# Block 0 of a hybrid mixer layer projected weight slice by weight slice, the retention step reordered

### What is the reference?

```python
mod = silu(c) @ ada_w + ada_b            # shift_m, scale_m, gate_m, shift_f, scale_f, gate_f
h = x * (1 + scale_m) + shift_m          # x: [2048, 1024] on each core
z = h @ w_in                             # [1024, 3584]: cg, xin, bg, q, k, v, g of 512 columns each
u = cg * xin                             # short convolution over 3 tokens
y_conv = bg * (w[0] * u[t-2] + w[1] * u[t-1] + w[2] * u[t])
q, k = rotary(q), rotary(k) * 128 ** -0.5      # 4 heads of 128
# retention in chunks of 128 tokens: decayed causal scores within a chunk,
# and a state [128, 128] per head that goes from chunk to chunk
r = head_groupnorm(retention(q, k, v))
mix = concat(y_conv, silu(g) * r) @ w_out
x1 = layernorm(alpha * x + gate_m * mix)
h2 = x1 * (1 + scale_f) + shift_f
out = layernorm(alpha * x1 + gate_f * ((silu(h2 @ w_gate) * (h2 @ w_up)) @ w_down))
```

### What was edited?

The first block's q, k, v and g are no longer made tile by tile: each of the slices 3 to 6 is multiplied with all four tiles when it has landed, and block 1's x is transposed right after. The loop then has steps 1 to 15, of which the first three have no projection; the convolutions are spread at one a step. The state product goes to PSUM bank 6, ahead of the retention output in the same bank, and no longer to bank 5; the transposes of y go to bank 5. The rotary tables lose their decay (768 columns for four tiles instead of 1536 for each), and the decay is put on v and on the epsilon of the head norm. Eight of the x1 transposes move to step 15, and three gate/up steps stand among what was steps 16 and 17. The order of the small loads changes, and some SBUF places. Cut to its core:

```diff
--- before.py
+++ after.py
+    for n in range(1, 12):
+        if n in (2, 3, 4, 5):
+            x(n, 2, (0, 2, 5, 6)[n - 2], (2, 5, 6, 8)[n - 2])
+        if n in (8, 9):
+            x(n, 3, 4 * (n - 8), 4 * (n - 7))
+        first, last = (n + 3, n + 4) if n < 10 else (13, 15) if n == 10 else (15, 16)
+        for i in range(first, last):
+            conv(n, i // 4, i % 4)
+        if n <= 8:
+            F[n].insert(len(F[n]) - 1, ("ada", n - 1))
...
-    F[16] += [("h2", g) for g in range(8)]
+    o = F[15]
+    F[15] = [o[0], ("h2", 0), ("h2", 1), o[1], ("h2", 2), ("h2", 3), o[2], ("h2", 4), ("h2", 5), o[3], ("h2", 6), ("h2", 7)]
     out(16, 8)
+    out(17, 9)
     F[17] += [("h2", g) for g in range(8, 16)]
-    out(17, 9)
...
+    for fi in range(3):
+        loads.append((0, fi))
+        gu(0, fi, 0)
+    for fi in range(3):
+        gu(0, fi, 1, fi)
+        P.append(("aff", fi))
+        P.append(("out", 10 + fi))
...
+    rope_d = din("rope", [NB, 128, 768])
...
+    adal = [adab[0], A.alloc([8, 512], BF16, at=Y0 - 8192)]
...
+    qk_t = [A.alloc([1024], BF16, at=Y0 + 16384 + 2048 * i) for i in range(4)] + [qk_tm[n % 2] for n in range(4, NT)]
+    v_t = [A.alloc([512], BF16, at=G0 + 8192 + 1024 * i) for i in range(4)] + [v_tm[n % 2] for n in range(4, NT)]
+    sg_t = [A.alloc([512], F32, at=Y0 + 24576 + 2048 * i) for i in range(4)] + [sg[n % 2] for n in range(4, NT)]
...
+            e.wait_ge(d_win[3], 16)
+            for t in range(4):
+                e.wait_ge(s["dve_u"], t + 1)
+                proj_first(t, 0, 4 + t).then_inc(s["pe_qk"], 1)
+            e.wait_ge(d_win[4], 16)
+            for t in range(4):
+                e.wait_ge(s["dve_yc"], t + 1)
+                proj_first(t, 1, t).then_inc(s["pe_qk"], 1)
+            e.wait_ge(d_win[5], 16)
+            for t in range(4):
+                e.wait_ge(s["dve_rb"], t + 1)
+                proj_first(t, 2, 4 + t).then_inc(s["pe_vg"], 1)
+            e.wait_ge(d_win[6], 16)
+            for t in range(4):
+                e.wait_ge(s["dve_rb"], 4 + t + 1)
+                proj_first(t, 3, t).then_inc(s["pe_vg"], 1)
+            e.wait_ge(s["d_x"], 128)
+            for dc in range(8):
+                if dc < 4:
+                    e.wait_ge(s["act_v"], dc + 1)
+                else:
+                    e.wait_ge(s["act_sg"], dc - 3)
+                x_group(dc, (dc + 4) % 8)
...
+            def transpose_qk(n):
+                e.wait_ge(s["pl_qk"], 2 * n + 2 if n >= 4 else n + 5)
+                if n == 0:
+                    e.wait_ge(s["d_idb"], 16)
+                    e.wait_ge(s["act_h"], 6)
+                if n >= 2:
...
+            def state(n):
+                e.wait_ge(s["act_v"], n + 1)
+                if n == 0:
+                    e.wait_ge(s["act_h"], 7)
+                else:
+                    e.wait_ge(s["act_rn"], 4 * n)
+                for h in range(4):
+                    ins = e.matmul(ps[6][:, h * 128:(h + 1) * 128], lhsT=qk_t[n][:, 512 + h * 128:512 + (h + 1) * 128],
+                                   rhs=v_t[n][:, h * 128:(h + 1) * 128], start=True, stop=True)
+                ins.then_inc(s["pe_T"], 1)
+
+            def transpose_y(n):
+                e.wait_ge(s["dve_yret"], n + 1)
+                e.wait_ge(s["dve_pm"], min(n + 2, NT))
+                if n == NT - 1:
+                    e.wait_ge(s["act_yT"], NT - 1)
+                for h in range(4):
+                    ins = e.transpose(psb[5][:, h * 128:(h + 1) * 128], yret[:, h * 128:(h + 1) * 128], identb)
+                ins.then_inc(s["pe_try"], 1)
+
+            def retention(n):
+                e.wait_ge(s["dve_pm"], n + 1)
+                if n < NT - 1:
+                    e.wait_ge(s["dve_u32a"], n + 1)
...
+            for n in range(1, NT):
+                transpose_qk(n - 1)
+                if n < 4:
+                    for it in FILL[n][:-2]:
+                        fill(it)
+                else:
+                    e.wait_ge(s["act_h"], 8 * (n // 4) + 4)
+                    e.wait_ge(s["dve_rb"], 2 * n)
+                    proj_tok(n, 0, s["pe_qk"])
+                scores(n - 1)
+                if n >= 4:
+                    e.wait_ge(s["act_sg"], n)
+                    proj_tok(n, 2, s["pe_vg"])
+                state(n - 1)
+                if n >= 2:
+                    transpose_y(n - 2)
+                for it in FILL[n][-2:] if n < 4 else FILL[n]:
...
+                retention(n - 1)
...
+            transpose_qk(NT - 1)
+            gate_up(0)
+            scores(NT - 1)
+            gate_up(1)
+            transpose_y(NT - 2)
+            for it in FILL[16]:
+                fill(it)
+            retention(NT - 1)
+            gate_up(2)
+            for it in FILL[17][:-4]:
+                fill(it)
+            transpose_y(NT - 1)
+            for it in FILL[17][-4:]:
...
+            def v_evac(n, bk):
+                for h in range(4):
+                    hs = slice(h * 128, (h + 1) * 128)
+                    ins = e.activation(out=v_t[n][:, hs], in_=ps[bk][:, hs], func=AF.Copy, scale=vdec[:, h:h + 1])
+                ins.then_inc(s["act_v"], 1)
...
+            def rotate(r, n, bk):
+
+                tab = rope[(n // 4) % 2][:, n % 4, :]
+                src = ps[bk].rearrange("p (h t f) -> p h t f", h=4, t=2)
+                ctab = tab[:, 0:64].unsqueeze(1).unsqueeze(1).to_broadcast([128, 4, 2, 64])
+                stab = tab[:, 64:192].rearrange("p (t f) -> p t f", t=2).unsqueeze(1).to_broadcast([128, 4, 2, 64])
...
+                    shift_heads(n - 2)
+                if n < 4:
+                    for it in FILL[n][:-2]:
+                        fill(it)
+                else:
+                    rotate(2 * n, n, 0)
+                    rotate(2 * n + 1, n, 1)
...
+                    gate_heads(n - 2)
+                mask(n - 1)
+                e.wait_ge(s["pe_T"], n)
+                if n > 1:
+                    e.wait_ge(s["act_u16"], n - 1)
+                e.tensor_tensor(out=U32, in0=ps[6].rearrange("p (h i) -> p h i", h=4), in1=U32, op=ALU.add).then_inc(s["dve_u32a"], 1)
+                e.wait_ge(s["dve_u32a"], n)
...
+                head_stats(n - 1)
...
+            e.wait_ge(s["pe_x"], 8)
+            e.wait_ge(d_win[4], 16)
+            x_load(1)
+            e.dma_start(out=rope[1].rearrange("p a b -> p (a b)"), in_=rope_d[1]).then_inc(d_rope[1], 16)
+            e.dma_start(out=G_m, in_=adabg_d[0:1, :].partition_broadcast(128)[:, 0, :]).then_inc(s["d_gates"], 16)
+            e.dma_start(out=G_f, in_=adabg_d[1:2, :].partition_broadcast(128)[:, 0, :]).then_inc(s["d_gates"], 16)
...
```

More of the change, by code:

```diff
@@ L181, in build @@
     maskT_d = din("maskT", [128, 128])
-    gL4_d = din("gL4", [128, 4])
-    rope_d = din("rope", [NT, 128, 1536])
+    dec_d = din("dec", [128, 12])
+    rope_d = din("rope", [NB, 128, 768])
     out_d = nc.dram_tensor("out", [S, D], F32, kind="ExternalOutput").ap()
@@ L239, in build @@
     ubuf = A.alloc([514], F32)
-    rope = A.alloc([1536], F32)
+    rope = [A.alloc([4, 192], F32) for i in range(2)]
     v_tm = [A.alloc([512], BF16) for i in range(2)]
     sg = [A.alloc([512], F32) for i in range(2)]
-    SG1 = A.off - 2048
     rA = [A.alloc([4, 2, 64], F32) for i in range(2)]
@@ L296, in build @@
         d_win = [s["d_win%d" % i] for i in range(7)]
+        d_rope = [s["d_rope%d" % i] for i in range(2)]
         d_xt = [s["d_xt%d" % i] for i in range(2)]
@@ L354, in proj_tok, with proj_first @@
                                        start=(kc == 0), stop=(kc == 7))
+                        if kc == 7:
+                            ins.then_inc(done, 1)
+            def proj_first(t, j, bk):
+                for kc in range(8):
+                    ins = e.matmul(ps[bk], lhsT=hT[0][:, kc, t * 128:(t + 1) * 128], rhs=win[:, 3 + j, kc, :],
+                                   start=(kc == 0), stop=(kc == 7))
                 return ins
@@ new lines, in transpose_qk @@
+            def transpose_qk(n):
[4 more added lines that the diff above has]
+                if n >= 2:
+                    e.wait_ge(s["act_yT"], n - 1)
+                for j in range(8):
+                    ins = e.transpose(psb[5][:, j * 128:(j + 1) * 128], qk_t[n][:, j * 128:(j + 1) * 128], identb)
+                ins.then_inc(s["pe_trqk"], 1)
@@ new lines, in scores @@
+            def scores(n):
+                e.wait_ge(s["act_qkT"], n + 1)
+                for h in range(4):
+                    ins = e.matmul(ps[5][:, h * 128:(h + 1) * 128], lhsT=qkT[:, 4 + h, :], rhs=qkT[:, h, :], start=True, stop=True)
+                ins.then_inc(s["pe_S"], 1)
+            def state(n):
[8 more added lines that the diff above has]
+                ins.then_inc(s["pe_T"], 1)
@@ new lines, in transpose_y @@
+            def transpose_y(n):
[11 more added lines that the diff above has]
+                else:
+                    e.wait_ge(s["act_v"], NT)
+                    e.wait_ge(s["act_rn"], 4 * n)
```

(190 more changed lines are left out.)

277 lines of the change are left out of this document (58 added, 219 removed).

### Where does the old version spend its time?

One profiled execution on the slowest core, in us unless ns is written; L12 is line 12 of the kernel. 1 busy time (PEld: TensorE's weight loads), 2 busy tenths in 40 slices (PEclk: granted clock), 3 DMA queues, 4 the chain that ended last, 5 costly groups with the idle time before them and its releaser, 6 DMA issues.

```text
span 938.6 us, 12577 instructions; the slowest of 8 cores (933.6 to 938.6 us)
## 1 busy us (share of the span) xinstructions
PE 801.0 (85%) x4248; PEld 390.1 (42%) x4248; DVE 444.8 (47%) x779; ACT 216.0 (23%) x341; POOL 296.6 (32%) x271
## 2 busy tenths in 40 slices
PE   2074688898899799769999999999999999999892
PEld 2031244454454344444445444444444444444340
DVE  0034145656556567524645885422222432256767
ACT  1020142442353224452144110001111001122221
POOL 4001122253343243302223561013222016556546
PEclk9579799999999999879999999999999999999997
DMA  9999946295522339105658895025365009963213
GB/s 188 182 157 178 190 116 153 69 192 147 122 83 72 117 92 223 46 22 86 95 68 135 113 156 67 1 68 73 63 90 68 1 23 135 105 76 89 90 45 134
DMA packets 112621, 96.96 MB, mean 103 GB/s; under 512 B 79920, under 2 KB 99632, under 8 KB 112560
## 3 DMA queue, kind: packets, MB, share of 16 engines
q0 software_dynamic: 96720, 39.33, 36.3%
q1 hardware_dynamic: 15840, 56.84, 18.7%
HBM read 127.09 MB, written 8.39 MB: 144 GB/s over the span
## 4 chain that ended last, share of the span: by engine, by line
PE 68%; DVE 11%; issue 6%; DMA 5%; POOL 3%; ACT 3%; another core or an unknown queue 2%; DVEq 0%; POOLq 0%; ACTq 0%
PE ps L518 30%; PE ps L543 13%; PE ps L353 10%; PE ps L345 7%; DMA arena<-w_in 5%; PE ps L402 4%; DVE arena L724 3%; DVE arena L851 1%; PE ps L409 1%; DVE arena L701 1%; POOL arena L910 1%; DVE arena L694 1%; DVE arena L739 1%; PE ps L339 1%
## 5 line engine op out<-in xcount | busy, mean ns | idle before, releaser
L518 PE MATMUL ps<-arena 128*128 128x512 bf16 x1408 | 309.0, 380 | 3.8 <-DVE arena L831 3.8
L518 PEld LDWEIGHTS ps<-arena 128*128 128x128 bf16 x1408 | 138.1, 98 | 170.8 <-issue 6.7
L543 PE MATMUL ps<-arena 128*128 128x512 bf16 x704 | 154.4, 379 | 2.6 <-DVE arena L851 2.6
L831 DVE TENSOR_TENSOR arena<-ps,arena 128x512 bf16<-128x512 f32 x88 | 60.6, 690 | 186.7 <-PE ps L518 143.5
L353 PE MATMUL ps<-arena 128*128 128x512 bf16 x512 | 117.7, 384 | 21.3 <-DMA arena<-w_in 21.3
L643 ACT ACTIVATE arena<-ps 128x512 f32<-128x512 f32 x88 | 52.0, 595 | 274.3 <-PE ps L518 274.2
L543 PEld LDWEIGHTS ps<-arena 128*128 128x128 bf16 x704 | 68.7, 98 | 86.4 <-issue 4.0
L345 PE MATMUL ps<-arena 128*128 128x512 bf16 x384 | 91.4, 396 | 9.7 <-DVE arena L712 5.8
L962 POOL TENSOR_TENSOR arena<-arena 128x1024 bf16<-128x1024 f32 x22 | 52.2, 2371 | 99.3 <-PE ps L543 99.2
L353 PEld LDWEIGHTS ps<-arena 128*128 128x128 bf16 x512 | 49.2, 99 | 76.7 <-issue 25.0
L924 POOL DMA_DIRECT2D arena<-w_gate x37 | 34.9, 944 | 124.1 <-PE ps L518 124.0
(11 more groups left out here) (80 smaller groups left out, 735.4 us busy)
## 6 DMA issues: line engine op xcount, KB each, us to landing
arena<-x SPq DMA_DIRECT2D x32, 512.0 KB, 8.4
arena<-ada_w POOLq DMA_DIRECT2D x12, 1024.0 KB, 18.1
arena<-rope SPq DMA_DIRECT2D x16, 768.0 KB, 5.6
arena<-w_down SPq DMA_DIRECT2D x22, 512.0 KB, 4.2
arena<-w_gate POOLq DMA_DIRECT2D x37, 256.0 KB, 4.5
arena<-w_up POOLq DMA_DIRECT2D x37, 256.0 KB, 5.2
out<-arena SPq DMA_DIRECT2D x15, 512.0 KB, 2.6
arena<-w_in POOLq DMA_DIRECT2D x7, 1024.0 KB, 66.4
```

Source lines behind the costliest of these rows:

```text
L518: ins = e.matmul(ps[pb + gu], lhsT=wgu[w][:, gu, kc, :], rhs=h2T[b][:, kc, :], start=(kc == 0), stop=(kc == 7))
L543: ins = e.matmul(ps[pb + half], lhsT=aT[:, tb, fi, t * 128:(t + 1) * 128], rhs=wd_s[:, fi, half * 512:(half + 1) * 512], start=(fi == 0), ...
L831: e.tensor_tensor(out=aT[:, b, fi, :], in0=ps[2 * (k % 2) + 1], in1=sgate[k % 4], op=ALU.mult).then_inc(s["dve_a"], 1)
```

### What were the times without the change?

| what | value |
| --- | --- |
| time, median of 3 runs | 940.71 us (939.31 to 943.96) |
| profiled execution, its own time | 940.11 us |
| its span (slowest core) | 938.6 us; cores 933.6 to 938.6 |
| TensorE (PE) busy | 801.0 us, 85% |
| VectorE (DVE) busy | 444.8 us, 47% |
| ScalarE (ACT) busy | 216.0 us, 23% |
| GpSimd (POOL) busy | 296.6 us, 32% |
| mean granted TensorE clock | 0.948 (0.944 to 0.953) |

### What did the forecast say?

The prediction took TensorE to wait for the weights until 102.6 us and to be the limit after that. Gains of 17 + 2 + 2 + 6 = 27 us turn 940.7 into about 914 us, 8 in 10 between 902 and 927.

### Faster or slower?

Run time went up by 0.75%.

The kernel takes 949.11 us (947.68 to 950.03, 6 runs), beside 940.92 us for the kernel before in the same comparison; the ratio is 1.0075, 95% interval 1.006 to 1.009. It is slower, by 7 to 8 us.

A forecast was written before the change was run, and what follows sets the result against it.

The forecast's parts named there:

- The start: Before 102.6 us: ten first-block products fill TensorE's wait for weights, 17 us; a smaller rope table brings the last slice 2 sooner.
- Steady steps. Work is the same: In the loop's steps: same work, serial retention chain; the new order shortens the scores' wait for the q/k copy, 2 us gained.
- The rival: In 15 steps the state product waits for normalized heads and late mask and gate hold transposes: 30 us, about 944; no separate chance.
- The drain: From 400 to 440 us: three gate/up steps fill TensorE's idle time and the x1 transposes' wait for copies, 6 us gained.

### Why was the prediction wrong?

The main cause: in steps 1 to 3, from which the change takes the projections, TensorE waits for work that could have run but stands behind other work in ScalarE's and VectorE's queues, and this loses all that the start gains, 19 us against 15. With only the order within these three steps changed (fillers' copies ahead of the head norm, mask ahead of the convolution) the kernel took 929.7 us instead of 949.1; the retention of tile 2 started 19.4 us sooner.

- **The start, where ten of the first block's products were to fill the wait for the last weights for 17 us and a smaller table to bring these 2 us sooner, was nearly right.** By 114.1 us, 12 products more were done than before at 108.2 us; 20.7 us of work less the 5.9 between the two times gives 15 us. The rest went to the last slice's products: they began at 104.3 us, not sooner than the 102.6 of before, and took 9.8 us instead of 7, at a granted clock of 0.75 between 100 and 120 us.
- **The step that failed is "Steady steps. Work is the same", with its gain of 2 us.** It priced the work, not what the moved products had been covering. Before, each of steps 1 to 3 had 7 us of projections, half of them between the q/k transposes and the scores and half behind the scores; without them, the waits for ScalarE and for the mask came to 20 us there, and the granted clock to 0.81 between 114 and 176 us, so that nearly the same matmuls took 6 us more than with the new order (40.8 us beside 34.8 at 0.96). These steps lost 19 us. With the first block made tile by tile again, and the list of fillers put back with it, the retention of tile 2 started at 172.1 us, as in the change (172.0): the start's gain and 15 of these 19 us cancel. The other 4 us stand in that kernel too, and which part of the change costs them is open.
- **The rival (the state product waits for normalized heads and the transposes of y for the mask, 2 us in each of 15 steps, 944 us) was near the outcome and right on the late mask, but not on the reason.** The state product waited only 3.0 us in all. The transposes of y did wait 20.7 us for the mask. But with the swap of the two PSUM banks undone the kernel took 949.8 us: the q/k transposes then waited 15.2 us for the state's update; 5 us were won in steps 1 to 3 and 6.5 lost in steps 4 to 11. In steps 2 and 3, which hold 8.0 of the 20.7 us, the mask came late because VectorE did the convolution first; with the mask put ahead 2.2 were left there.
- **Steps 4 to 11, forecast with the same 2 us of gain, lost 11 us.** The prediction did not look at GpSimd's scaling of w_out. It overlaps VectorE's operations on SBUF, which on the profiled core took 18.5 us more than when alone (before the change 4.5 us: 2.4 in the halo's copy, 2.1 in a small product). Placed beside the rotations out of PSUM, on top of the new order, it left 4.8 us of this and let undisturbed cores end 12.5 us sooner; steps 4 to 11 then took 141.3 us, beside 141.4 before the change. The even spread of the convolutions was still in place there, so no cost of its own shows; with pairs again 5 us were gained, but the collision shrank too.
- **The drain, forecast 6 us, came out at 6 by luck.** The gate and up products moved ahead were to fill TensorE's idle time there. From the retention of tile 11 to the first down product, where that idle time lies, nothing was gained (230.7 us before, 232.0 after, medians of the cores), and TensorE's waits there add up to 21.7 and 20.0 us on the profiled cores. The 6 us came in the step before it, step 12 (23.2 to 16.9 us): there the output projection had waited 3.8 us for the last scaling of w_out, which the change places one step earlier, and TensorE's granted clock was 0.85 before and 1.00 after. The prediction did not name this; no run moved that scaling alone.

So 914 us failed for lack of two terms, some 19 us in steps 1 to 3 and 11 in steps 4 to 11, beside a start of 15 and 6 us in step 12: 940.9 - 15 + 19 + 11 - 6 is 950, and 949.1 was measured.

### What carries over to other kernels?

When work moves into idle time, look at the place that it leaves: which waits did it cover there, and what stands in each engine's queue behind those waits? Work that is ready helps nothing when it is queued behind an instruction that waits; put copies that free a PSUM bank ahead of a long dependent chain, and the mask ahead of the convolution. And place GpSimd's long SBUF operations beside VectorE's work out of PSUM. Last, look for a gain at the place for which it was forecast: here 6 us came as forecast, but elsewhere.

### What did the runs show of the hardware?

A VectorE operation with both inputs in SBUF took 2 to 3 us longer beside GpSimd's 2.3 us multiplication, whether it had 512 elements a partition or 4. In the change, a tap of the convolution took 3.74 us instead of 0.75; the state scaling (L937) that takes 0.69 us alone took 2.68 beside the scaling of w_out (L1092; start us, us, engine and line):

```profile
242.91 2.33 POOL L1092 TENSOR_TENSOR arena<-arena 128x1024 bf16<-128x1024 f32 x1
...
243.11 2.68 DVE L937 TENSOR_TENSOR arena<-arena 128x512 f32<-128x512 f32 x1
```

With the scaling of w_out put ahead of the rotary adds, the head norm's shift of 4 elements a partition went from 163 to 1198 ns on average, with 2.23 us beside each multiplication. The rotations, with one input in PSUM, stayed at 0.68 to 0.69 us beside it (means of 676 to 687 ns in the kernels looked at). The Trainium skill, "SBUF — State Buffer", section "Who interferes with whom", says that a VectorE instruction with two SBUF inputs contends with a GpSimd instruction that reads SBUF, and one with at most one SBUF input, outside the modes that use two ports, does not; the traces agree in these numbers. A copy of two elements from SBUF to SBUF was held up as well, 452 ns on average in the change instead of 161; the same section names copies among the operations that can contend.
